# One-hots in token pairs, gate parts in one operation, and the weights' remainder on VectorE for 128 chunks

**Profile.** The page is one execution under the profiler, slowest core; times in us unless marked ns, Lnnn a source line. Parts: engine busy times, 40 slices in busy tenths (PEclk is TensorE's granted clock), DMA queues, the critical chain, the costliest instruction groups (busy, mean ns, idle before and its releaser), DMA issues.

```text
span 1292.7 us, 22881 instructions
## 1 busy us (share of the span) xinstructions
PE 1125.5 (87%) x7526; PEld 963.3 (75%) x7526; DVE 841.7 (65%) x1136; ACT 530.8 (41%) x1057; POOL 771.3 (60%) x519
## 2 busy tenths in 40 slices
PE   7399999999999989888888887778778778899997
PEld 6166888848999989888888886556556556788885
DVE  1014333220899930699999998999999999544443
ACT  2025324222767767433333333333233233455554
POOL 0000000001799998788888877666566566799996
PEclk9698999999999999989899988888888788999999
DMA  9763231311355545433434343333332232456553
GB/s 295 186 235 131 77 93 44 131 39 59 114 165 176 163 162 178 135 129 127 130 114 143 116 130 108 106 127 98 97 130 97 97 130 97 148 194 194 189 189 125
DMA packets 59556, 174.52 MB, mean 135 GB/s; under 512 B 5007, under 2 KB 19504, under 8 KB 59528
## 3 DMA queue, kind: packets, MB, share of 16 engines
q1 hardware_dynamic: 58408, 170.99, 40.2%
q0 software_dynamic: 1120, 3.15, 1.4%
HBM read 171.50 MB, written 2.62 MB: 135 GB/s over the span
## 4 chain that ended last, share of the span: by engine, by line
issue 35%; PE 31%; DVE 23%; POOL 7%; DVEq 2%; ACT 1%; DMA 0%; POOLq 0%; ACTq 0%
PE ps L962 31%; DVE B L893 10%; POOL lo L392 7%; DVE A L888 6%; DVE marks L889 5%; DVE wl L907 1%; ACT wh L593 0%; DVE big L901 0%; PE ps L965 0%; DMA x_early<-x 0%; DVEq L907 0%; DVEq L893 0%; DVEq L901 0%; ACT big L638 0%; DVEq L937 0%
## 5 line engine op out<-in xcount | busy, mean ns | idle before, releaser
L392 POOL TENSOR_TENSOR lo<-raw,hi 128x512 fp32r<-128x512 f32 x512 | 768.4, 1516 | 461.3 <-ACT hi L562 449.4
L562 ACT CAST hi<-raw 128x512 fp32r<-128x512 f32 x512 | 317.5, 621 | 510.4 <-PE ps L962 509.1
L962 PE MATMUL ps<-xh,hi 128*128 128x256 f32 x1024 | 300.6, 294 | 11.5 <-POOL lo L392 9.5
L962 PE MATMUL ps<-xl,hi 128*128 128x256 f32 x1024 | 295.4, 288 | 0.0
L962 PE MATMUL ps<-xh,lo 128*128 128x256 f32 x1024 | 294.7, 288 | 0.0
L962 PE MATMUL ps<-hi,wh 128*128 128x512 f32 x512 | 218.2, 426 | 64.5 <-DVE wl L907 64.5
L893 DVE TENSOR_TENSOR B<-marks,g_part 128x512 bf16<-128x512 bf16 x192 | 245.7, 1332 | 7.5
L962 PEld LDWEIGHTS ps<-xh,hi 128*128 128x128 f32 x1024 | 203.0, 198 | 14.2 <-POOL lo L392 12.8
L962 PE MATMUL ps<-lo,wh 128*128 128x512 f32 x512 | 211.1, 412 | 0.0
L962 PE MATMUL ps<-hi,wl 128*128 128x512 f32 x512 | 211.0, 412 | 0.0
L962 PEld LDWEIGHTS ps<-xl,hi 128*128 128x128 f32 x1024 | 202.8, 198 | 0.0
(11 more groups left out here) (191 smaller groups left out, 880.6 us busy)
## 6 DMA issues: line engine op xcount, KB each, us to landing
raw<-u_t SPq DMA_DIRECT2D x128, 512.0 KB, 3.5
raw<-v_t SPq DMA_DIRECT2D x128, 512.0 KB, 3.5
big<-w_in SPq DMA_DIRECT2D x10, 1024.0 KB, 5.7
area<-w_out SPq DMA_DIRECT2D x1, 4096.0 KB, 13.2
big<-w_query SPq DMA_DIRECT2D x1, 4096.0 KB, 12.8
big<-w_in SPq DMA_DIRECT2D x1, 2784.0 KB, 44.9
big<-w_in SPq DMA_DIRECT2D x1, 2048.0 KB, 18.6
area<-w1k SPq DMA_DIRECT2D x1, 2048.0 KB, 50.9
```

What stands on the lines that cost most here:

```text
L392: nc.gpsimd.tensor_tensor(lo[:, b:b + KH * P], raw[:, a:a + KH * P], as_f32(hi[:, b:b + KH * P]), ALU.subtract).then_inc(lo_ready, 1)
L562: nc.scalar.copy(hi[:, b:b + KH * P], raw[:, a:a + KH * P]).then_inc(hi_ready, 1)
L962: return nc.tensor.matmul(o, lhsT, rhs, start=start, stop=stop, **kw)
```

**Timings so far.**

- median of 3 runs: 1294.8 us (1292.7 to 1296.26)
- profiled execution: time and span: 1292.7 us, the lowest of the three
- PE busy: 1125.5 us (87%)
- PEld busy: 963.3 us (75%)
- DVE busy: 841.7 us (65%)
- POOL busy: 771.3 us (60%)
- ACT busy: 530.8 us (41%)
- mean granted clock of TensorE: 0.936
- HBM: 135 GB/s over the span

**Computes.**

```python
q = (xt @ w_query).reshape(T, H, 2, PEER_KEY_DIM // 2)          # H = 8 heads
s = jnp.einsum('thpd,hpkd->thpk', q, sub_keys)                  # 128 keys a side
s_top, i_top = lax.top_k(s, K)                                  # K = 16
cand = s_top[:, :, 0, :, None] + s_top[:, :, 1, None, :]
best, pick = lax.top_k(cand.reshape(T, H, K * K), K)
expert = ...        # first index * 128 + second index
g = jax.nn.softmax(best, axis=-1)
a = gelu(einsum('chkd,cd->chk', u[expert], x))
y = einsum('chk,chkd->cd', g * a, v[expert])
out = rmsnorm(h + y, ln_final_g)
```

**Change tried.** Three things. The tokens of a step are laid out in pairs: A is [pair, key, token of the pair], so that two tokens' values for one key are neighbours, and so are their two indices in `i1T` and `i2T`; `iotaB` holds each key number twice. PE reads the one-hots of one token at a step of two elements. The three gate parts are interleaved by pair, and the three multiplications of a step become one of 1536 elements. And for chunks 64 to 127 of u and 0 to 63 of v the remainder is computed by DVE, between its other operations; the semaphore `lo_ready` becomes `lo_pool` and `lo_dve`.

```diff
-        B_ = [sb(f"B{n}", [P, 2 * TB * HALF], bf16) for n in range(3)]
+        B_ = sb("B", [P, 2 * 3 * TB * HALF], bf16)
-        iotaB = sb("iotaB", [P, NK], bf16)
+        iotaB = sb("iotaB", [P, NK * PAIR], bf16)
-        A = [part(A_, s * TB * NK, TB, NK) for s in range(2)]
-        B = [[part(b, s * TB * HALF, TB, HALF) for b in B_] for s in range(2)]
+        A = [part(A_, s * TB * NK, TB // PAIR, NK, PAIR) for s in range(2)]
+        B = [part(B_, s * 3 * TB * HALF, TB // PAIR * 3, HALF, PAIR) for s in range(2)]
+        gp = part(gp_, 0, T // PAIR, 3, PAIR)
+        iota2 = part(iotaB, 0, NK, PAIR)
...
-            with pool.Fori(0, 2 * NK // RING) as it:
...
+            with pool.Fori(0, LOOPS) as it:
+                for s in range(RING):
+                    remainder(it, s)
+            with pool.Fori(3 * LOOPS, 4 * LOOPS) as it:
+                for s in range(RING):
+                    remainder(it, s)
...
-            vec.tensor_copy(iotaB[:, :], iotaS)
-            link(vec.tensor_copy(gp[0][:, :], gT[:, :]))
+            for j in range(PAIR):
+                vec.tensor_copy(iota2[:, :, j], iotaS)
+            link(vec.tensor_copy(gp[:, :, 0], pairs(gT[:, :])))
...
+            def remainder(c, slot, f):
+                dve.wait_ge(hi_ready, c * 2 + (f + 1))
+                a, b = slot * D + f * KH * P, slot % 2 * D + f * KH * P
+                vec.tensor_tensor(lo[:, b:b + KH * P], raw[:, a:a + KH * P], as_f32(hi[:, b:b + KH * P]),
+                                  ALU.subtract).then_inc(lo_dve, 1)
+            def spread_firsts(n, s):
+                tok = ds(n * TB, TB)
+                ids = pairs(i1T[:, tok]).unsqueeze(2).to_broadcast([P, TB // PAIR, NK, PAIR])
+                vec.tensor_tensor(A[s], spread(iota2, TB // PAIR), ids, ALU.is_equal)
+            def spread_seconds(n, s, half):
...
+                if not (half == 0 and isinstance(n, int) and n == 0):
                     dve.wait_ge(ab_ready, n + half * STEPS)
+                vec.tensor_tensor(b, spread(iota2[:, half * HALF:(half + 1) * HALF], TB // PAIR), ids,
+                                  ALU.is_equal).then_inc(b_marked, 1)
+            def spread_weights(n, s, half):
                 dve.wait_ge(b_marked, n + (half * STEPS + 1))
-                for m in range(3):
-                    last = vec.tensor_tensor(B[s % 2][m], b, bcast(gp[m][:, tok], HALF), ALU.mult)
-                last.then_inc(ab_ready, 1)
+                b = part(marks, 0, TB // PAIR, HALF * PAIR)
+                g = gp_[:, ds(n * (3 * TB), 3 * TB)].rearrange("p (a b) -> p a b", b=PAIR)
+                vec.tensor_tensor(B[s], b.unsqueeze(2).to_broadcast([P, TB // PAIR, 3, HALF * PAIR]),
+                                  g.unsqueeze(2).to_broadcast([P, TB // PAIR * 3, HALF, PAIR]),
+                                  ALU.mult).then_inc(ab_ready, 1)
...
+            def first_half(it, s, first=False, last=False):
+                n, c, q = it * UNROLL + s, it * RING + (2 * s + HALF), 1 - s
+                n1, half1 = (0, 1) if last else (n + 1, 0)
+                remainder(c + 1, (2 * s + 1) % RING, 0)
+                remainder(c + 1, (2 * s + 1) % RING, 1)
+                if first:
+                    dve.wait_ge(gelu_done, HALF)
+                else:
+                    weigh(n - 1, q, 0)
+                spread_firsts(n1, q)
+                remainder(c + 2, (2 * s + 2) % RING, 0)
+                spread_seconds(n1, q, half1)
+                remainder(c + 2, (2 * s + 2) % RING, 1)
+                spread_weights(n1, q, half1)
+            def second_half(it, s, first=False, last=False):
+                n, v, q = it * UNROLL + s, it * RING + 2 * s, 1 - s
+                c = v + NK
+                remainder(c + 1, (2 * s + 1) % RING, 0)
+                rest_of_w(v + 1, 1)
+                remainder(c + 1, (2 * s + 1) % RING, 1)
+                if not first:
+                    weigh(n - 1, q, 1)
+                if not last:
+                    spread_firsts(n + 1, q)
+                    remainder(c + 2, (2 * s + 2) % RING, 0)
+                if not last:
+                    rest_of_w(v + 2, 0)
+                    spread_seconds(n + 1, q, 1)
+                    remainder(c + 2, (2 * s + 2) % RING, 1)
+                    spread_weights(n + 1, q, 1)
+            spread_firsts(0, 0)
+            spread_seconds(0, 0, 0)
+            spread_weights(0, 0, 0)
+            for f in range(2):
+                remainder(HALF, 0, f)
...
+                    a, j = divmod(t, PAIR)
                     for m in range(3):
-                        last = mm(o, A[s % 2][:, t], B[s % 2][m][:, t], start=m == 0, stop=m == 2)
+                        last = mm(o, A[s % 2][:, a, :, j], B[s % 2][:, a * 3 + m, :, j], start=m == 0, stop=m == 2)
```

More of the change, by code:

```diff
@@ L49 @@
 TB = 8
+PAIR = 2
 HALF = NK // 2
@@ L220, in build @@
         i1T, i2T = sb("i1T", [P, T], bf16), sb("i2T", [P, T], bf16)
-        gp = [sb(f"g_part{n}", [P, T], bf16) for n in range(3)]
-        iotaB = sb("iotaB", [P, NK], bf16)
+        gp_ = sb("g_part", [P, 3 * T], bf16)
+        iotaB = sb("iotaB", [P, NK * PAIR], bf16)
         xh, xl = sb("xh", [P, KT * T], f32r), sb("xl", [P, KT * T], f32r)
-        A = [part(A_, s * TB * NK, TB, NK) for s in range(2)]
-        B = [[part(b, s * TB * HALF, TB, HALF) for b in B_] for s in range(2)]
+        A = [part(A_, s * TB * NK, TB // PAIR, NK, PAIR) for s in range(2)]
+        B = [part(B_, s * 3 * TB * HALF, TB // PAIR * 3, HALF, PAIR) for s in range(2)]
+        gp = part(gp_, 0, T // PAIR, 3, PAIR)
+        iota2 = part(iotaB, 0, NK, PAIR)
         as_f32 = lambda ap: ap.bitcast(fp32)
@@ L362, in _ @@
                 load(u_t, s, s)
-            with sp.Fori(1, NK // RING) as it:
+            with sp.Fori(1, LOOPS + 1) as it:
                 for s in range(RING):
-                    sp.wait_ge(lo_ready, (it * RING + s - RING + 1) * 2)
+                    sp.wait_ge(lo_pool, (it * RING + s - RING + 1) * 2)
                     load(u_t, s, it * RING + s)
-            with sp.Fori(0, NK // RING) as it:
+            with sp.Fori(LOOPS + 1, 2 * LOOPS) as it:
                 for s in range(RING):
-                    sp.wait_ge(lo_ready, (it * RING + s + NK - RING + 1) * 2)
+                    sp.wait_ge(lo_dve, (it * RING + s - RING - HALF + 1) * 2)
+                    load(u_t, s, it * RING + s)
+            with sp.Fori(0, LOOPS + 1) as it:
+                for s in range(RING):
+                    sp.wait_ge(lo_dve, (it * RING + s + HALF - RING + 1) * 2)
+                    load(v_t, s, it * RING + s)
+            with sp.Fori(LOOPS + 1, 2 * LOOPS) as it:
+                for s in range(RING):
+                    sp.wait_ge(lo_pool, (it * RING + s - RING + 1) * 2)
                     load(v_t, s, it * RING + s)
@@ L385, in _, with remainder @@
             pool.dma_start(biasM, bass.AP(rev_dram, P - 1, [[DIST - 1, P], [P * DIST, H], [1, T]])).then_inc(bias_in, 16)
-            with pool.Fori(0, 2 * NK // RING) as it:
-                for s in range(RING):
[L389 to L393, removed]
+            def remainder(it, s):
+                for f in range(2):
+                    pool.wait_ge(hi_ready, (it * RING + s) * 2 + f + 1)
+                    a, b = s * D + f * KH * P, s % 2 * D + f * KH * P
+                    nc.gpsimd.tensor_tensor(lo[:, b:b + KH * P], raw[:, a:a + KH * P],
+                                            as_f32(hi[:, b:b + KH * P]), ALU.subtract).then_inc(lo_pool, 1)
+            with pool.Fori(0, LOOPS) as it:
+                for s in range(RING):
+                    remainder(it, s)
+            with pool.Fori(3 * LOOPS, 4 * LOOPS) as it:
+                for s in range(RING):
+                    remainder(it, s)
             pool.wait_ge(half_used, 3 * NK)
@@ L872, in _ @@
             bigT = part(big, 0, NK, T).rearrange("p c t -> p t c")
+            pairs = lambda z: z.rearrange("p (a b) -> p a b", b=PAIR)
             dve.wait_ge(pT_ready, 1)
-            vec.tensor_copy(iotaB[:, :], iotaS)
-            link(vec.tensor_copy(gp[0][:, :], gT[:, :]))
-            link(vec.tensor_tensor(g_rest[:, :], gT[:, :], gp[0][:, :], ALU.subtract))
-            link(vec.tensor_copy(gp[1][:, :], g_rest[:, :]))
-            link(vec.tensor_tensor(g_rest2[:, :], g_rest[:, :], gp[1][:, :], ALU.subtract))
@@ L879, in _ @@
-            link(vec.tensor_copy(gp[2][:, :], g_rest2[:, :]))
-            def spread_picks(it, s, half):
-                n = it * UNROLL + s
-                tok = ds(n * TB, TB)
-                a, b = A[s % 2], part(marks, 0, TB, HALF)
-                if not (half == 0 and isinstance(it, int) and it == 0 and s == 0):
+            for j in range(PAIR):
+                vec.tensor_copy(iota2[:, :, j], iotaS)
+            link(vec.tensor_copy(gp[:, :, 0], pairs(gT[:, :])))
+            link(vec.tensor_tensor(pairs(g_rest[:, :]), pairs(gT[:, :]), gp[:, :, 0], ALU.subtract))
@@ new lines, in _ @@
```

(61 more changed lines are left out.)

17 lines of the change are left out of this document (6 added, 11 removed).

**Effect.** New time over old: 0.8763, so faster.

The changed kernel takes 1134.4 us (1133.5 to 1137.0, 4 runs), the kernel before 1293.75 in the same runs: a ratio of 0.8763, with an interval of 0.8738 to 0.8788. Forecast was 1136. Its profiled execution took 1134.9 with a span of 1133.1. An execution of the changed kernel lasts 1.8 us longer than its span, while the prediction took 1292.7 us for both time and span of the kernel before. Like for like, the saving was forecast as 158.7 us and measured as 159.6 by the spans (1292.7 to 1133.1) and 159.35 by the medians.

The account below looks back on a forecast made before the run. DVE's queue was taken to bound both stretches, with PE next. Start 526.11 plus 6.3, 2.5, 209.6, 1.6, 201.6, 1.6 and 0.3 gave 949.6 against 1108.3, 158.7 us less: 1134.0, median 1136, range 1124 to 1195.

Parts of the forecast that it names:

- PE, a step of B and of C: PE's need per two-chunk step: 6.55 us in B (u's last 64 chunks), 6.30 in C (v's first 64).
- DVE's sum in C: DVE's operations per step in v's first 64 chunks: 6.04 us, under PE's 6.30 by only 0.26.
- lo on DVE, start to start: Each half-chunk remainder subtraction moved from POOL to DVE: 0.60 us, four a step, 2.40 together.
- A, marks, B in pairs: Paired pick operations on DVE: one-hots A 0.60 us and marks 0.33, single gate operation B 0.87; no-pairing rival's chance 0.10.
- PE's late start of B: Entry to u's last 64 chunks: PE's first remainder stands behind DVE's casts and first one-hots, 6.3 us late.
- half clock behind it: After PE's wait at the entry to u's last 64 chunks, the lower clock costs 2.5 us.
- u to v: Change from u to v: PE waits for the chain weigh, wh, wl; 1.6 us remain without POOL.
- length of C with its end: v's first 64 chunks: 201.6 us of steps, 1.6 for waits and 0.3 at the end.
- strided reads of PE: PE's pick matmuls reading every second 16-bit value: taken as no cost; rival that strided weights cost PE, chance 0.12.
- POOL in the way: POOL's subtractions slow DVE: 128x512 operations take 1580 ns in the median, 677 at least; without POOL 0.60 us taken.
- The gate operation: Three DVE gate operations of 512 elements become one of 1536: 0.87 us in pairs, 1.68 singly, against 3 x 0.60.
- C's addition of 1.6 us: In v's first 64 chunks, where PE's and DVE's sums almost meet, 0.05 us a step added for waits.

Follow-up runs that it names:

- experiment 4: The changed kernel with one more DVE operation of A's size in each step, into an unread tile: 1148.4 us, ratio 0.8872 to before.
- experiment 3: The changed kernel with pairs and the single gate operation, but POOL computing all remainders as before: 1161.1 us, ratio 0.8955 to the kernel before.
- experiments 1: Against the changed kernel, only the remainder moves to DVE: one-hots one token at a time, three gate operations; 1206.1 us, ratio 0.9308 to before.
- experiment 2: The changed kernel with one token at a time instead of pairs, gate parts still in one operation: 1198.1 us, ratio 0.9246 to before.
- Experiment 6: The changed kernel with the gate parts in three operations of 512 elements, still in pairs: 1136.6 us, ratio 0.8777 to before.
- experiment 9: The changed kernel with POOL keeping the remainders of u's last 64 chunks, DVE subtracting only for v's first 64: 1130.3 us, ratio 0.8724.

**Why the prediction was right, step by step.**

| step | forecast | measured |
|---|---|---|
| PE, a step of B and of C | 6.55, 6.30 (+ 0.05) | 6.60, 6.32 |
| DVE's sum in C | 6.04 | 6.12 (experiment 4), 6.13 by starts |
| lo on DVE, start to start | 0.60 | 0.60 |
| A, marks, B in pairs | 0.60, 0.33, 0.87 | 0.60, 0.34, 0.87 |
| PE's late start of B | 6.3 | 6.39 (531.29 for 524.90), 6.14 of it idle |
| half clock behind it | 2.5 | 1.8 |
| u to v | 1.6 | 1.56 (2.42 with POOL still subtracting, experiment 3) |
| B, from 526.11 (524.90) to the first matmul on v | 220.0 | 221.1 |
| length of C with its end | 203.5 | 202.4 |
| strided reads of PE | 0 (up to 2.2 a set) | 0.02 to 0.03 a set |

*That DVE's queue set both stretches, and that PE would be next*, is shown: experiments 1 and 2 make DVE the bound again and give its sums, experiment 4 moves C by the added length less the margin and leaves B alone.

*Pairs.* Taken from a one-source row and a rule; experiment 2 shows it for two sources, 1.22 to 0.69 us for 1024 elements, 61 us of the total. Of the Trainium skill the tier table of "VectorE: DVE Perf Modes" (twice the rate for 16-bit tensor_tensor at unit step) agrees with that. The Trainium skill's "Vector Engine (DVE) Microarchitecture Reference", Measured stream behaviour, has 1.73 ns a column where one source hops each element; if a pair that is read again counted as a hop, A would by that figure, as an estimate, take about 0.95 from start to start. The measured 0.60 decides against that reading.

*POOL in the way.* The forecast held that its absence frees DVE, and in the changed kernel the DVE operations of B and C have their free prices. What I made of it in experiment 3 was too simple: the sum of both engines' recorded lengths was no bound in B, where two of the three DVE operations fell into POOL's pause. The Trainium skill ("SBUF — State Buffer", Who interferes with whom) has a DVE instruction with two SBUF inputs contend with a GpSimd instruction that reads SBUF, by an exclusive lock. The trace agrees for each instruction: B's 1.82 us is POOL's rest plus its own 0.87, while `weigh`, with one input in PSUM, has 1.35 beside POOL and 1.34 without.

*The gate operation.* The prediction priced it in DVE's sum and never said that under a PE bound it is worth nothing. Experiment 6 shows that. The same holds for B's remainder (experiment 9), which was priced only as part of a DVE sum; with pairs and POOL the first stretch is PE's as well.

*Mis-sized terms:* `weigh` 1.24 instead of 1.18 (read from a single instance), the half clock by 0.7 us, C's addition of 1.6 us of which about 0.7 was needed, and the pick set: 0.71 is one set of the lower group, and the mean in the changed kernel is 0.76, of which 0.02 is the step of two. So B came out 1.1 us longer than forecast and C 1.1 shorter, and their sum of 423.5 is exact by luck. The profiled run also began B 1.2 us sooner than the kernel before, and it was that much ahead at the first matmul on u (326.40 against 327.64), before anything that the change touches. The mechanism is shown; that 1136 and 1134.4 lie only 1.6 us apart is better than the parts deserve.

What stays open is why the pick sets fall into two groups, 0.73 and 0.79, before the change as well as behind it. The 6 us by which the profiled run of experiment 3 reached B late stand already at its first matmul on u (332.44 against 326.40). From 100 to 150 us, before the part of the kernel that is edited, its clock was 0.80 where the changed kernel had 0.93; why it was lower there is open too.

**What to carry to other kernels.**

Give each engine its own sum for one step, with prices read where its neighbour is quiet, and the larger sum is the step; then an edit on the smaller side is worth nothing, however large it looks in busy time, as long as that side stays the smaller one. For two-source operations on 16-bit data make the innermost run of every operand two neighbours long, the broadcast one too. When work moves to an engine whose queue is in order, look first at the place where the stretch begins: the one wait of 6 us there, with the half clock behind it, was the largest loss left, and the first chunks' subtractions, moved ahead, recovered 8 us.

**What was not expected of the hardware.**

A POOL subtraction and a DVE operation with two SBUF inputs find a rhythm: with a pause of 0.8 us a step on POOL two of three DVE operations ran free (0.67 and 0.40 us), and the stretch lost nothing, although its step of 6.60 us holds POOL's four subtractions (4.9 us without the time they stood behind B) and 1.8 us of DVE. In C, where the pause came at other operations, three of them cost 1.1 us more each. And reading 128 weight columns and 64 moving columns of 16 bits at a step of two costs PE about a nanosecond a matmul (0.02 to 0.03 us a set of 24).
